# Delta rule: the block inverses on GpSimd in place of VectorE

**Profiler page.** One profiled execution on the slowest core, in us unless ns is written; L12 is line 12 of the kernel. 1 busy time (PEld: TensorE's weight loads), 2 busy tenths in 40 slices (PEclk: granted clock), 3 DMA queues, 4 the chain that ended last, 5 costly groups with the idle time before them and its releaser, 6 DMA issues.

```text
span 2023.3 us, 30601 instructions
## 1 busy us (share of the span) xinstructions
PE 1982.4 (98%) x12760; PEld 1521.3 (75%) x12760; DVE 1055.3 (52%) x2283; ACT 619.6 (31%) x1264; POOL 0.2 (0%) x4
## 2 busy tenths in 40 slices
PE   8899999999999999999999999999999999999999
PEld 6688788788878885676675665855765688888888
DVE  4656666666552045655653145642477464566522
ACT  4333433433421224444433143323355210000000
POOL 0000000000000000000000000000000000000000
PEclk9899999999999999999999999999999999999999
DMA  5333443442432421112112322110101133333130
GB/s 179 104 106 115 114 136 87 139 138 79 140 104 66 123 79 34 35 35 68 34 42 76 86 74 63 44 43 21 42 22 42 42 111 97 98 85 84 63 130 21
DMA packets 236756, 162.00 MB, mean 80 GB/s; under 512 B 52691, under 2 KB 230731, under 8 KB 236363
## 3 DMA queue, kind: packets, MB, share of 16 engines
q1 hardware_dynamic: 236619, 160.05, 27.3%
HBM read 155.94 MB, written 4.08 MB: 79 GB/s over the span
## 4 chain that ended last, share of the span: by engine, by line
PE 88%; DVE 7%; ACT 2%; DMA 1%; issue 1%; SPq 0%; DVEq 0%; ACTq 0%
PE PS L2815 14%; PE PS L2043 13%; PE PS L2053 7%; PE PS L932 5%; PE PS L1793 4%; PE PS L872 4%; PE PS L1795 3%; PE PS L495 3%; PE PS L1798 3%; PE PS L1968 3%; PE PS L472 2%; PE PS L1001 2%; PE PS L914 2%; PE PS L915 2%; DVE scr L3421 1%; PE PS L3024 1%
## 5 line engine op out<-in xcount | busy, mean ns | idle before, releaser
L2815 PE MATMUL PS<-hn_all,ring 128*128 128x264 f32 x1536 | 390.8, 392 | 0.0
L2815 PEld LDWEIGHTS PS<-hn_all,ring 128*128 128x128 f32 x1536 | 279.8, 191 | 47.5 <-issue 6.6
L932 PE MATMUL PS<-big,ring 128*128 128x256 f32 (+1 forms) x384 | 111.8, 451 | 0.0
L932 PEld LDWEIGHTS PS<-big,ring 128*128 128x128 f32 x384 | 72.8, 191 | 35.8 <-issue 29.3
L3421 DVE SCALAR_TENSOR_TENSOR scr<-scr,vecs 128x528 f32<-128x528 f32 x96 | 73.5, 766 | 31.9 <-ACT scr L3148 29.6
L1793 PE MATMUL PS<-ring,hn_all 128*128 128x256 f32 x384 | 88.0, 382 | 0.0
L2043 PE MATMUL PS<-hn_all,scr 128*128 128x256 f32 x352 | 85.0, 386 | 0.4 <-DVE hn_all L2538 0.4
L2043 PE MATMUL PS<-scr 128*128 128x256 f32 x352 | 83.9, 380 | 1.0 <-DVE scr L2530 0.9
L1793 PEld LDWEIGHTS PS<-ring,hn_all 128*128 128x128 f32 x384 | 71.5, 190 | 10.5 <-issue 0.8
L2043 PEld LDWEIGHTS PS<-hn_all,scr 128*128 128x128 f32 x352 | 68.0, 194 | 10.1 <-DVE hn_all L2538 0.8
L2043 PEld LDWEIGHTS PS<-scr 128*128 128x128 f32 x352 | 67.0, 191 | 11.0 <-DVE scr L2530 2.1
(11 more groups left out here) (511 smaller groups left out, 3718.4 us busy)
## 6 DMA issues: line engine op xcount, KB each, us to landing
ring<-in_w_mod SPq DMA_DIRECT2D x24, 1024.0 KB, 5.9
ring<-in_gdn_w_in SPq DMA_DIRECT2D x16, 1024.0 KB, 5.9
ring<-in_w_in SPq DMA_DIRECT2D x12, 1024.0 KB, 5.3
hn_all<-in_w_ffn_in SPq DMA_DIRECT2D x22, 512.0 KB, 4.8
ring<-in_w_ffn_in SPq DMA_DIRECT2D x22, 512.0 KB, 5.2
ring<-in_gdn_w_in SPq DMA_DIRECT2D x16, 512.0 KB, 5.3
ring<-in_gdn_w_out SPq DMA_DIRECT2D x8, 1024.0 KB, 6.9
ring<-in_mla_w_in SPq DMA_DIRECT2D x8, 1024.0 KB, 5.4
```

Of the source, the lines that this page charges most:

```text
L932: ins = mm(PS[:, MOUT[j % 2], x], wslot(m % 4, P, 16)[:, k, :], oq[:, k, x], start=(k == 0), stop=(k == 15))
L2815: ins = mm(o, wslot(slot_, 256)[:, k, m * P:(m + 1) * P], hn[:, k, b * HALF:(b + 1) * HALF], start=(k == 0), stop=(k == KD - 1))
```

**Old kernel.**

| | us |
|---|---|
| median of 3 runs (lowest to highest) | 2024.97 (2024.78 to 2025.51) |
| the profiled execution: its own time | 2025.11 |
| its span | 2023.3 |
| TensorE (PE) busy | 1982.4 (98%) |
| VectorE (DVE) busy | 1055.3 (52%) |
| ScalarE (ACT) busy | 619.6 (31%) |
| GpSimd (POOL) busy | 0.2, 4 instructions |

**Computes.**

```python
m = jnp.einsum('bhnid,bhnjd->bhnij', kb, k) * jnp.where(strict, decay, 0.0)
eye = jnp.eye(C, dtype=jnp.float32)
rhs = jnp.concatenate([vb, kb * jnp.exp(gc)[..., None]], axis=-1)
sol = lax.linalg.triangular_solve(m + eye, rhs, left_side=True, lower=True, unit_diagonal=True)
u, w = sol[..., :dv], sol[..., dv:]
...
def step(state, xs):
    u_c, w_c, qd_c, kd_c, a_c, gl_c = xs
    v_new = u_c - jnp.einsum('bhcd,bhde->bhce', w_c, state)
    o_c = jnp.einsum('bhcd,bhde->bhce', qd_c, state) + jnp.einsum('bhij,bhje->bhie', a_c, v_new)
    state = state * gl_c[..., None, None] + jnp.einsum('bhcd,bhce->bhde', kd_c, v_new)
    return state, o_c
```

**Patch.**

`block_inverses` is moved, with its operations unchanged, from VectorE's program into a program of its own on GpSimd, which runs it for the heads in turn. GpSimd waits on nd_in and raises sv_d as VectorE did, and its steps are linked by a semaphore of their own. VectorE's `invert(i)` no longer holds the call. The semaphore that the steps use is later reused by another stage.

```diff
- ... "fi1": ("sv_d", 8), "snap_d": ("conv", 32),
+ ... "fi1": ("sv_d", 8), "fo_mm": ("gp_chain", 216), "snap_d": ("conv", 32),
...
+        @block.gpsimd
+        def _(gp):
+            gp_link = Chain(gp, s["gp_chain"]).link
+            G = nc.gpsimd
+
+            def block_inverses(n):
+
+                gp.wait_ge(*up("nd_in", 32 * (n + 1)))
+                w = W16.rearrange("p (j i) -> p j i", i=B16)
+                for k in range(B16 - 2, 0, -1):
+                    x, y, size = slice(0, k), slice(k + 1, B16), B16 - 1 - k
+                    o = outer[:, 0:k * size].rearrange("p (j i) -> p j i", i=size)
+                    gp_link(G.tensor_tensor(o, w[:, x, k:k + 1].broadcast_to([MATS * NB16, k, size]),
+                                             w[:, k:k + 1, y].broadcast_to([MATS * NB16, k, size]), ALU.mult))
+                    ins = G.tensor_tensor(w[:, x, y], w[:, x, y], o, ALU.subtract)
+                    if k > 1:
+                        gp_link(ins)
+                ins.then_inc(s["sv_d"], 1)
+
+            for i in range(QK_HEADS):
+                block_inverses(i)
...
-            def block_inverses(n):
-
-                dve.wait_ge(*up("nd_in", 32 * (n + 1)))
...
             def invert(i):
                 n = i + 1
                 nxt = n < QK_HEADS
                 U = Ub[i % 2]
-                if i > 0:
-                    block_inverses(i)
                 attention_decays(i)
                 output_decays(i, 0)
                 output_decays(i, 1)
                 if nxt:
                     dve.wait_ge(*up("attn_d", i + 1))
                     chunk_gates(n)
-                if i == 0:
-                    block_inverses(i)
                 mod_part(i, 0)
```

More of the change, by code:

```diff
@@ L167 @@
     "osq": ("dmin_d", 26), "oss_d": ("qk_d", 8), "dmerge": ("nprep", 8), "gabs": ("attn_d", 8),
- "gde": ("invP", 24), "kdd_d": ("invT", 80), "fo0": ("nd_in", 256), "fo1": ("nu_out", 272), "fi_mm": ("egb_d", 8), "fi0": ("nu_in", 128), "fi1": ("sv_d", 8), "snap_d": ("conv", 32),
+ "gde": ("invP", 24), "kdd_d": ("invT", 80), "fo0": ("nd_in", 256), "fo1": ("nu_out", 272), "fi_mm": ("egb_d", 8), "fi0": ("nu_in", 128), "fi1": ("sv_d", 8), "fo_mm": ("gp_chain", 216), "snap_d": ("conv", 32),
     "mo0": ("go0", 32), "mo1": ("go1", 32), "mo2": ("go2", 32), "mo3": ("go3", 32), "mout": ("gout", 12),
@@ L434, in two_blocks @@
             gpair gmask gattn mix_d wo_in0 wo_in1 wo_mm x1_d sq3_d ms3 rs3_d mt3_d xm2_d nu_in sv_d egb_d hid_d
-            sg_d nd_in nu_out fo_mm xo_d out_st sq0_sum csil_z rev rr km_d h_in sqs_d""".split()
+            sg_d nd_in nu_out gp_chain xo_d out_st sq0_sum csil_z rev rr km_d h_in sqs_d""".split()
         s = {n: sem(n) for n in names}
```

**Outcome.** Run time went up by 0.96%.

The kernel after takes 2045.14 us (median of 4 runs, 2042.75 to 2046.14) against 2025.24 us for the kernel before on the same chips: 19.9 us longer, ratio 1.0096 with a 95% interval of 1.0083 to 1.0108.

A forecast was written before the change was run, and what follows sets the result against it. TensorE was taken to bound the stage, with only the inverse chain able to move the end. Head 0's +6.5 us, heads 1 to 6's +5 and head 7's +2.4 summed to +14 us: 2039 us, range 2024 to 2085.

The forecast's parts named there:

- That a freer VectorE gives almost nothing back: Whole stage: TensorE, busy 65.88 of 66 us, bounds it, so freeing VectorE gives almost nothing back.
- A step at twice VectorE's price, 12.9 us a head: The 28 steps on GpSimd: guessed at twice VectorE's 0.23 us each, so 12.9 us a head.
- On the Trainium skill: GpSimd's step price: the skill's 1.96 times for a long `tensor_tensor` would by itself give the same sum.
- Head 0: +6.5 us: Head 0: no head start and TensorE already waits 8.20 us there, so the slower steps add 6.5 us.
- Heads 1 to 6: 0.8 us over a slack of 1.5 us, from the landing of the inverse blocks, +5 us: Heads 1 to 6: 12.9 us of steps exceed the 12.1 us available before TensorE waits by 0.8, +5 us.
- Head 7: +2.4 us: Head 7: its chain has no slack left, so the later result adds 2.4 us.

**Why the prediction of a slower kernel was right, and where its sum was not.**

Forecast were 2039 us and measured 2045.14. The main cause: on GpSimd the 28 dependent steps of a head took 11.3 to 12.95 us against 6.45 on VectorE, and TensorE, which was busy for 65.88 of 66 us in this stage, paid where the result came late. In head 0 the steps lie open on the path: that cost 5.0 us. In heads 1 to 7 the late result held up the sync queue, and with it the reads of the inverse blocks and of the gate rows that stand behind it: that cost 15.1 us, direct waits and what followed from them. With head 0's steps on VectorE and VectorE's large operations held back until GpSimd was done, the kernel took 2025.80 us, as before the change.

- *That a freer VectorE gives almost nothing back.* Right. VectorE's busy time fell by 39 us and the program did not gain: its idle time before a convolution in a later head went from 4.19 to 6.51 us, since that operation waits for ScalarE and ScalarE for TensorE.
- *A step at twice VectorE's price, 12.9 us a head.* The sum was right (12.83 us in a later head), its parts were not foreseen. A free step takes 0.21 to 0.30 us plus about 0.08 to the next, by estimate 9.5 us for all 28 from these rows, so 1.5 times VectorE's. The other 3.3 us come from seven steps that were held up while VectorE ran operations with two SBUF inputs: 1.23 us beside one of 1.26 us. With the later ones of those operations held back, three steps fell from 1.23, 0.83 and 0.64 to 0.30, 0.28 and 0.29 us, and the head's steps took about 11.0 us.
- *On the Trainium skill.* Its GPSIMD Engine Reference (section 3) gives 1.96 times VectorE's time for a `tensor_tensor` of 2048 elements; a free step here, of 14 to 56 elements, is below that (0.21 to 0.30 us against 0.16 to 0.21). The Trainium skill's page SBUF — State Buffer (section "Who interferes with whom") says that a VectorE instruction with two SBUF inputs contends with a GpSimd instruction that reads SBUF, and that the pair of ports they share is an exclusive lock. The trace agrees: a step beside such an operation of 1.26 us took 1.23 us, and a step beside an operation with a PSUM input took 0.28 us.
- *Head 0: +6.5 us.* Right in kind, somewhat large: the wait rose from 8.2 to 13.15 us. Its steps took 11.3 us, not 12.9: four of them, not seven, were held up beside operations of VectorE.
- *Heads 1 to 6: 0.8 us over a slack of 1.5 us, from the landing of the inverse blocks, +5 us.* Right in size. In a later head the result was written out 15.50 us after the read of the blocks, against 13.27 before, so 2.2 us later; TensorE waited 0.72 us there, and 4.9 us in the six heads. But the chain was incomplete. The prediction left out what else stands in the queue behind the wait for the result: the read of the gate rows, which had a slack of 1.4 us, landed 0.7 us ahead of the blocks, and was what VectorE waited for in five of the six heads. With the gate rows read ahead of the wait, and GpSimd's steps still 12.86 us, the waits of heads 1 to 6 vanished and the kernel took 2032.73 us. The blocks too landed sooner then, 4.7 us after the issue of their read in place of 6.2, so what each of the two reads cost by itself is not shown.
- *Head 7: +2.4 us.* The loss from head 7 on was 2.4 us, but by another way: 1.9 us were a wait for modulation weights, whose load also stands behind that wait in the queue; the wait for the inverse went from 0.5 to 0.6 us.
- *What the sum left out.* In head 4 TensorE stopped for 3.15 us between two matmuls of one group, against 0.68 before, and then ran at a granted clock of 0.69 and 0.55 for 9 us; that head alone lost 5.9 us, though its wait for the inverse was 0.25 us. In head 1, behind a wait of 1.6 us, the granted clock fell to 0.50 (1.2 GHz) from 166 to 168 us, and the head lost 3.2 us. Heads 1 and 4 together lost 9.1 us where the sum had 1.6; the other terms came out 1.3 us lower in all. That is why it was 2045 and not 2039. The long stop was there with head 0 alone put back on VectorE (3.9 us), and not in the three kernels where the gate rows came in time (none with their read ahead of the wait, 0.3 and 0.6 us with VectorE's large operations held back), so in these runs it went with the late queue. What held TensorE there stays open: the trace shows a packet of the instruction queue landing between 386 and 388 us, during the stop and behind a load of 1 MB of modulation weights issued at 381.64, but no run isolated it.

**What to carry to other kernels.**

Before a chain is moved to a slower engine, follow what waits for its end, the in-order queue above all. Here the reads that stood behind that wait became late with it, and reading the gate rows ahead of the wait gave back 12.4 of 19.9 us while the steps stayed as slow. Price small steps on GpSimd with VectorE's operations beside them, and keep two-input operations of VectorE out of that stretch if they have time: one more wait on VectorE made this kernel 14.4 us faster. Freeing an engine that does not set the end bought nothing here: 39 us less work on VectorE, beside a TensorE busy for 65.88 of 66 us.

**What the runs showed of the hardware.**

- A GpSimd step that read SBUF beside a VectorE operation with two SBUF inputs ended only 0.16 us behind that operation (1.23 beside 1.26 us); a free one takes 0.21 to 0.30 us for 14 to 56 elements on 72 partitions, and the next dependent one starts about 0.08 us later.
- The read of 144 KB of inverse blocks landed 4.8 to 6.4 us after its issue in heads 1 to 6 when the read of 528 KB of gate rows had been issued 1.2 to 2.9 us ahead of it, and 3.5 to 4.7 us when that had been issued 7.7 to 9.3 us ahead.
- VectorE pays too: its two operations L3537 of 528 elements took 1.42 us together beside GpSimd and 1.33 when GpSimd was done, and a copy of 12 elements 0.27 against 0.16.
- A stop of 3.15 us on TensorE was followed by 9 us at a granted clock that averaged 0.69 and 0.55; the head lost 5.9 us in all.
